# A decoder trunk in fp32: the mixer's input projection and the memory keys and values as three fp32r products of split operands

## The chip, the cores and the metric
The kernel runs on one core of one Trainium2 chip. The metric is the device time of one launch in microseconds (us). The core has TensorE (PE: matmuls, and PEld: its weight loads), VectorE (DVE), ScalarE (ACT), GpSimd (POOL) and SyncE (SP), which here only issues transfers. The engines run in parallel, each in its own written order, and are held together by semaphores alone.

## What is computed
One layer of a decoder over T = 576 tokens (512 of a prompt, 8 samples of 8) with 1024 channels: a block of four parallel mixers, cross-attention into 256 memory tokens, and a mixture of 16 experts, each followed by a layer norm. The change touches the mixer's input projection and the memory's keys and values:
```python
def mixer_block(x, conv_buf, h0, pool_buf, s0, pos0, lb, p):
    z = jnp.einsum('btd,de->bte', x, p['w_in']) + p['b_in']          # 1024 -> 9 * 512 + 4 * 1024
    u, v, yg, xb, c, q, f, i, go, gz = jnp.split(z, SPLIT_POINTS, axis=-1)
    ...
    o_d, s_new = hgrn2(q, f, i, go, s0, lb, p['hgrn_norm_g'])        # 4 heads of 128, a gated recurrence
    ...
def memory_kv(mem, wk, wv):
    k = jnp.einsum('bmd,de->bme', mem, wk).reshape(B, M, X_HEADS, X_HDIM)
    v = jnp.einsum('bmd,de->bme', mem, wv).reshape(B, M, X_HEADS, X_HDIM)
```
Nine groups of z have 512 columns each: u, v, yg, xb, c, q, f, i, go. The tenth, gz, is made later, in the merge.

## The kernel before
**Splitting.** An fp32 product runs on TensorE as two matmul instructions at a reduced rate. The merge and the experts use another form instead: each operand is split into a part that fp32r holds (hi, a copy) and the rest (lo = value - hi), and a product becomes three fp32r matmuls: hi x hi, hi x lo, lo x hi. In the kernel before, the input projection (but gz) and the memory's keys and values are still plain fp32.

**Order.** `mixer_steps` writes one list of steps, and every engine walks through it in that order, doing its own share of each step. A step is `("z", group, j, half)`, a product of a group of z; `("kv", c)`, 256 columns of the memory's keys (c below 4) or values; `("hgrn", what, h)`, one of 15 parts of head h of the recurrence: prep, keys, state, diag, lev0 to lev8, out, norm. The z and kv steps are spread evenly between the parts of the heads. Then come the other mixers, interleaved with units of the merge, which multiplies every branch by its gate (gz).

**z steps.** For u, yg, xb, c, q, f and go a step multiplies 128 columns of weights (stationary) with half of the tokens (288 columns): 8 products over the 1024 channels. The token-major groups i and v take one step for each of five token tiles (the fifth has 64 tokens), with 2 x 256 columns of weights moving. A kv step has 2 x 8 products with 256 moving columns. Weights come in pieces of 1 MB through a ring of six slots (`ring`, `weight_plan`, L197 and on; the loads are issued by SP as slots become free), so up to six pieces are loaded ahead. ScalarE copies each result out (`z_out`, `kv_out`), with bias and function.

**Heads.** In a level step (`lev n`) VectorE forms two differences of cumulated logs for level n (L1699, L1700), ScalarE their exponential (L826), and VectorE scales q and k by the exponential of level n-1 (L1713, L1714). TensorE then multiplies these (`level`), waiting for `hg_x` of the same step. VectorE masks and adds the product one step later (L1723, L1728). The keys step waits for scaled keys (L1650), the state step for masked values (L1661), the out step for the summed attention, the norm step for ScalarE's squares. VectorE has nothing to do in z and kv steps, ScalarE only the copy.

**Start.** For each tile VectorE makes the statistics and scaling of the first layer norm, TensorE transposes the tile, ScalarE copies it to `xT`, and TensorE makes i of the tile. Then memory, parameters and states are transposed, and the list goes on with q of head 0.

**End of the stage.** After the last z step ScalarE copies xT to `x_hi` (8 times 576 columns), and GpSimd (3) and VectorE (5) make `x_lo`. TensorE starts merge unit 0 once head 3 is done, all of x_lo is there, and GpSimd has split the first gate weights (L2278, L2280).

## Time and profile before
| | us |
|---|---|
| median of 3 runs (lowest, highest) | 1603.87 (1600.2, 1605.99) |
| the profiled execution | 1602.28 |
| its span, first to last instruction | 1600.5 |
| TensorE busy | 1426.1 |
| VectorE busy | 717.4 |
| ScalarE busy | 532.4 |
| GpSimd busy | 223.9 |
| mean granted TensorE clock | 0.953 of full speed |

The profile is one execution. Busy time counts instructions of an engine, overlapping ones once. A wait is idle time of an engine, put down to what ended it. The chain that ended last is followed back from the last instruction, at each step to what released it. "DMA to landing" is the time from the issue of a transfer until its data is there. The granted clock is 1.0 at 2.4 GHz and 0.5 at 1.2 GHz. All matmuls but the transposes show as line 1050, that of a helper; tiles tell them apart.

### The profile page before, as it was taken

To read this page: it belongs to the slowest core of one execution; us is meant where nothing else is said; L and a number is where in the kernel's file an instruction comes from. 1 tells how busy PE (TensorE), PEld (TensorE's weight loads), DVE (VectorE), ACT (ScalarE), POOL (GpSimd) and SP (SyncE) were. 2 spreads that over 40 slices of the span, in tenths; PEclk is the share of its full clock that TensorE was granted. 3 is DMA by queue.
4 is the path that set the end of the run, shared out by engine and by line. 5 is a ranking of instruction groups with operands and counts; after the bars stand their busy time and mean duration, and the time that the engine had idled before them with its cause. 6 is when DMAs were issued, how large, how long until landed. Compare 5 with 4: busy or idle time off the path is not lost.

```text
span 1600.5 us, 18578 instructions
## 1 busy us (share of the span) xinstructions
PE 1426.1 (89%) x7329; PEld 1177.0 (74%) x7329; DVE 717.4 (45%) x1059; ACT 532.4 (33%) x727; POOL 223.9 (14%) x207
## 2 busy tenths in 40 slices
PE   4989989899897769889899999998798599999996
PEld 3767868677685657778799987776587488888772
DVE  4015134142344546772111134023253789898865
ACT  1234321413513023431000100124401377877760
POOL 4200000000004323222233300001100100010011
PEclk9999999999998979999999999999998699999998
DMA  9523313222001122224422260023743399999974
GB/s 329 178 101 107 99 56 117 60 81 92 16 1 49 50 59 60 60 60 132 131 74 72 85 210 27 27 106 145 277 163 112 126 330 394 393 393 394 393 275 158
DMA packets 175091, 239.84 MB, mean 150 GB/s; under 512 B 6048, under 2 KB 108633, under 8 KB 174881
## 3 DMA queue, kind: packets, MB, share of 16 engines
q1 hardware_dynamic: 153776, 177.98, 32.9%
q0 software_dynamic: 14832, 52.57, 9.3%
q10 hardware_dynamic: 6401, 8.15, 1.6%
q8 instruction: 57, 0.93, 0.2%
q14 instruction: 25, 0.20, 0.0%
HBM read 214.08 MB, written 24.60 MB: 149 GB/s over the span
## 4 chain that ended last, share of the span: by engine, by line
PE 40%; DMA 5%; DVE 2%; SPq 2%; issue 2%; ACT 1%; POOL 0%; DVEq 0%; POOLq 0%; ACTq 0%
PE bank L1050 38%; DMA expert_weights<-in_e_wg_dram 2%; SPq L683 2%; DMA kv_k<-in_cache_mem_k_dram 1%; DMA gate_weights<-in_w_in_dram 1%; ACT kv_t L726 1%; PE bank L1471 1%; PE bank L1070 0%; DVE x_tok L2177 0%; DVE small L2167 0%; SPq L672 0%; DMA kv_v<-in_cache_mem_v_dram 0%; PE bank L1479 0%; DMA xg<-x_scratch,table 0%; DMA yb<-expert_rows,ints 0%
## 5 line engine op out<-in xcount | busy, mean ns | idle before, releaser
L1050 PE MATMUL bank<-xT,ring 128*128 128x288 f32 x1152 | 295.4, 417 | 0.0
L1050 PEld LDWEIGHTS bank<-xT,ring 128*128 128x128 f32 x1152 | 222.5, 195 | 63.0 <-issue 1.5
L1951 DVE TENSOR_TENSOR expert_weights_lo<-expert_weights,expert_weights_hi 128x2048 fp32r<-128x2048 f32 x96 | 218.1, 2287 | 39.4 <-ACT expert_weights_hi L974 39.0
L974 ACT ACTIVATE expert_weights_hi<-expert_weights 128x2048 fp32r<-128x2048 f32 x96 | 183.3, 1917 | 44.0 <-DMA expert_weights<-in_e_wg_dram 17.5
L1050 PE MATMUL bank<-x_hi,gate_weights_hi 128*128 128x288 f32 x512 | 168.6, 329 | 24.6 <-DVE ob L1739 11.9
L1050 PE MATMUL bank<-x_lo,gate_weights_hi 128*128 128x288 f32 x512 | 156.2, 305 | 0.0
L1050 PE MATMUL bank<-x_hi,gate_weights_lo 128*128 128x288 f32 x512 | 156.1, 305 | 0.0
L1050 PE MATMUL bank<-ob,branch_weights 128*128 128x288 f32 (+1 forms) x512 | 134.5, 406 | 0.0
L874 ACT ACTIVATE gate<-bank,pc 128x288 f32<-128x288 f32 x64 | 31.6, 500 | 283.0 <-PE bank L1050 271.6
L1050 PEld LDWEIGHTS bank<-x_hi,gate_weights_hi 128*128 128x128 f32 x512 | 102.2, 200 | 29.4 <-issue 12.9
L1050 PE MATMUL bank<-expert_weights_hi,xgT_hi 128*128 128x512 f32 x256 | 103.2, 403 | 6.1 <-DVE xgT_lo L2138 6.1
L1050 PEld LDWEIGHTS bank<-ob,branch_weights 128*128 128x128 f32 x512 | 93.4, 189 | 20.3
L1050 PEld LDWEIGHTS bank<-x_lo,gate_weights_hi 128*128 128x128 f32 x512 | 101.8, 199 | 2.5
L1050 PE MATMUL bank<-expert_weights_lo,xgT_hi 128*128 128x512 f32 x256 | 101.5, 396 | 0.0
L1050 PE MATMUL bank<-expert_weights_hi,xgT_lo 128*128 128x512 f32 x256 | 101.5, 396 | 0.0
L1900 DVE TENSOR_TENSOR prod<-gate,bank 128x288 f32<-128x288 f32 x48 | 21.7, 453 | 177.6 <-PE bank L1050 151.5
L1050 PEld LDWEIGHTS bank<-x_hi,gate_weights_lo 128*128 128x128 f32 x512 | 101.3, 198 | 0.0
L1050 PE MATMUL bank<-ring,xT 128*128 128x256 f32 (+1 forms) x320 | 75.6, 397 | 4.9 <-DMA ring<-in_w_in_dram 4.9
L2280 POOL TENSOR_TENSOR gate_weights_lo<-gate_weights,gate_weights_hi 128x1024 fp32r<-128x1024 f32 x32 | 78.4, 2451 | 4.2 <-POOL gate_weights_hi L2278 2.9
L2278 POOL CAST gate_weights_hi<-gate_weights 128x1024 fp32r<-128x1024 f32 x32 | 36.0, 1126 | 270.2 <-DMA gate_weights<-in_w_in_dram 270.2
L735 ACT ACTIVATE small<-small 128x1 f32<-128x1 f32 (+1 forms) x25 | 5.0, 202 | 205.1 <-DVE small L1595 174.8
L1050 PEld LDWEIGHTS bank<-ring,xT 128*128 128x128 f32 (+1 forms) x320 | 59.6, 189 | 18.0 <-DMA ring<-in_w_in_dram 5.3
(404 smaller groups left out, 2180.4 us busy)
## 6 DMA issues: line engine op xcount, KB each, us to landing
expert_weights<-in_e_wg_dram SPq DMA_DIRECT2D x32, 1024.0 KB, 13.4
expert_weights<-in_e_wu_dram SPq DMA_DIRECT2D x32, 1024.0 KB, 14.0
expert_weights<-in_e_wd_dram SPq DMA_DIRECT2D x32, 1024.0 KB, 13.6
gate_weights<-in_w_in_dram SPq DMA_DIRECT2D x32, 512.0 KB, 3.8
ring<-in_w_in_dram SPq DMA_DIRECT2D x24, 512.0 KB, 6.6
branch_weights<-in_w_branch_dram SPq DMA_DIRECT2D x32, 256.0 KB, 3.2
kv_k<-in_cache_mem_k_dram POOLq DMA_DIRECT2D x8, 1024.0 KB, 7.2
kv_v<-in_cache_mem_v_dram POOLq DMA_DIRECT2D x8, 1024.0 KB, 5.3
```

What stands on the lines that cost most here:

```text
L683: sp.dma_start(w_raw[n % RAW][:], piece_source(kind, e, part)).then_inc(w_landed[n % RAW], 16)
L726: act.activation(dst, ps[0:rows, cols[0]:cols[1]] if len(dst.shape) == 2 else ps[0:rows, cols[0]:cols[1]].rearrange("p (a b) -> p a b", a= ...
L735: act.activation(small[0:rows, o + 15:o + 16], small[0:rows, o + 14:o + 15], ACT.Sqrt).then_inc(ln_std, 1)
L874: act.activation(gate[:, b, :], bank[b][:, 0:HALF], ACT.Sigmoid, bias=pc[:, bass.ds(col, 1)]).then_inc(free[b], 1)
L974: act.activation(w_hi[n % HIS][:], w_raw[n % RAW][:], ACT.Copy).then_inc(w_hi_done, 1)
L1050: return pe.matmul(out, lhsT, rhs, start=start, stop=stop)
L1471: m = pe.transpose(ps[:, P * e:P * e + P], xg[:, u, P * c:P * c + P], ident)
L1900: dve.tensor_tensor(prod[:, half, :], gate[:, half, :], bank[nb][:, 0:HALF], ALU.mult).then_inc(free[nb], 1)
L1951: dve.tensor_tensor(w_lo[n % RAW][:], w_raw[n % RAW][:], w_hi[n % HIS][:].bitcast(F32), ALU.subtract).then_inc(w_lo_done, 1)
L2278: pool.tensor_copy(g_hi[d % 2][:], g_raw[d % 2][:]).then_inc(g_hi_done, 1)
L2280: pool.tensor_tensor(g_lo[d % 2][:], g_raw[d % 2][:], g_hi[d % 2][:].bitcast(F32), ALU.subtract).then_inc(g_lo_done, 1)
```

## The change
The z and kv steps use three fp32r products of split operands.
- **x**: while the tiles are transposed at the start, ScalarE copies each to `x_hi`, and VectorE makes `x_lo` from PSUM. `xT` is no longer written here, and the splitting at the end of the stage goes. The transposed memory is split in the same way into `mem_hi` and `mem_lo`.
- **Weights**: 52 pieces of 512 KB take the place of the 1 MB pieces: 128 columns x 1024 channels for the feature-major groups, 256 columns x 512 channels for i, v, keys and values (two pieces for a step). There are 4 buffers of raw pieces (`z_raw`; the rest `z_lo` is written over the raw piece) and 3 of hi parts (`z_hi`). SP loads piece n when the last step on piece n-4 is done. `z_done` names, for the step that ends piece n, piece n+3: at the end of that step ScalarE copies it (`z_weights_hi`, which waits for its load and for the step), and VectorE makes its rest at the same place of its order (`z_weights_lo`). TensorE waits for `z_lo_done` before it uses a piece.
- **Steps**: i and v now have two steps for each tile, 256 columns each, first halves of all tiles and then second halves. kv steps are placed anew. The new order of the stage, with * at a step that ends a piece (KV ends two):
```
0prep go0.0 go0.1* q1.0 q1.1* 0keys f1.0 f1.1* 0state KV0* 0diag go1.0 0lev0 0lev1 go1.1* 0lev2 KV1* 0lev3 go2.0 0lev4
go2.1* 0lev5 0lev6 go3.0 0lev7 go3.1* 0lev8 KV2* 0out xb0.0 0norm xb0.1* q2.0 q2.1* 1prep f2.0 f2.1* KV3* c0.0 1keys
c0.1* 1state xb1.0 1diag xb1.1* 1lev0 1lev1 KV4* 1lev2 c1.0 1lev3 c1.1* 1lev4 KV5* 1lev5 1lev6 xb2.0 1lev7 xb2.1* 1lev8
q3.0 1out q3.1* 1norm f3.0 f3.1* c2.0 2prep c2.1* KV6* xb3.0 xb3.1* 2keys KV7* 2state c3.0 2diag c3.1* 2lev0 yg0.0
2lev1 2lev2 yg0.1* 2lev3 u0.0 2lev4 u0.1* 2lev5 2lev6 yg1.0 2lev7 yg1.1* 2lev8 u1.0 2out u1.1* 2norm yg2.0 yg2.1* u2.0
3prep u2.1* yg3.0 yg3.1* u3.0 3keys u3.1* 3state v0.0 3diag v1.0 3lev0 v2.0 3lev1 3lev2 v3.0 3lev3 v4.0* 3lev4 v0.1
3lev5 v1.1 3lev6 3lev7 v2.1 3lev8 v3.1 3out v4.1* 3norm
```
- **GpSimd**: its bias sum of i, its loads and stores of the recurrence's states and its first gate weights are put into the step order; its three rests of x go.

```diff
 def mixer_steps():
 
-    steps = [("z", "i", t, 0) for t in range(NT)]
+    steps = [("z", "i", t, n) for n in range(2) for t in range(NT)]
     steps += [("z", g, 0, n) for g in ("q", "f") for n in range(2)]
-    rest = [("z", g, j, n) for g, j in z_units() for n in range(1 if g == "v" else 2)]
+    rest = [("z", g, j, n) for g, j in z_units() for n in range(2)] + [("z", "v", t, n) for n in range(2) for t in range(NT)]
     for c in range(8):
-        rest.insert(4 * c + 2, ("kv", c))
+        rest.insert(2 * ((3 * c + 2) // 2) + c, ("kv", c))
     for h in range(1, KW):
         at = 15 * h - 13
         rest[at:at] = [("z", g, h, n) for g in ("q", "f") for n in range(2)]
...
+Z_RAW, Z_HI = 4, 3
...
+        z_done = {}
+    for n, name in enumerate(z_chunks):
+        z_done.setdefault(z_last[name], []).append(n + Z_HI)
...
+            groups = {"u": GU, "yg": GY, "xb": GX, "c": GC, "q": GQ, "f": GF, "go": GO}
+            for n, name in enumerate(z_chunks):
+                if n >= Z_RAW:
+                    b, use = uses[z_last[z_chunks[n - Z_RAW]]]
+                    sp.wait_ge(full[b], use + 1)
...
+                sp.dma_start(z_part(z_raw[n % Z_RAW], name), src).then_inc(z_landed[n % Z_RAW], 16)
+                if n == 3:
                     sp.dma_start(cst[:, C_ID + P:], cst_in[:, C_ID + P:]).then_inc(ld_masks, 16)
...
+            def z_weights_hi(n):
+                act.wait_ge(z_landed[n % Z_RAW], 16 * (n // Z_RAW + 1))
+                if n >= Z_HI:
+                    b, use = uses[z_last[z_chunks[n - Z_HI]]]
+                    act.wait_ge(full[b], use + 1)
+                act.activation(z_hi[n % Z_HI][:], z_raw[n % Z_RAW][:], ACT.Copy).then_inc(z_hi_done, 1)
+
+            def next_weights(step):
+                for n in z_done.get(step_units(step)[0], ()):
+                    if n < len(z_chunks):
+                        z_weights_hi(n)
+
             for t in range(NT + 2):
                 if t < NT:
                     deviation(t, TILES[t])
+                if t < Z_HI:
+                    z_weights_hi(t)
                 if 1 <= t <= NT:
                     for s in range(2):
-                        copy_out(f"xT{t - 1}{'ab'[s]}", xT[:, 4 * s:4 * s + 4, (t - 1) * P:(t - 1) * P + TILES[t - 1]],
-                                 (0, 4 * TILES[t - 1]))
+                        ps, _ = arrived(act, f"xT{t - 1}{'ab'[s]}")
+                        rows = TILES[t - 1]
+                        act.activation(x_hi[:, 4 * s:4 * s + 4, (t - 1) * P:(t - 1) * P + rows],
+                                       ps[:, 0:4 * rows].rearrange("p (a b) -> p a b", a=4), ACT.Copy).then_inc(x_hi_done, 1)
                 if t >= 2:
                     z_out(("z", "i", t - 2, 0))
+            next_weights(("z", "i", NT - 1, 0))
+            for t in range(NT):
+                z_out(("z", "i", t, 1))
+            next_weights(("z", "i", NT - 1, 1))
             for k in range(4):
-                copy_out(f"memT{k}", memT[:, 2 * k:2 * k + 2, :], (0, 512))
+                ps, _ = arrived(act, f"memT{k}")
+                act.activation(mem_hi[:, 2 * k:2 * k + 2, :], ps[:, :].rearrange("p (a b) -> p a b", a=2),
+                               ACT.Copy).then_inc(mem_hi_done, 1)
             copy_out("par", pc[:, 0:PAR_N], (0, PAR_N))
...
-            for step in steps[NT:]:
+            for step in steps[2 * NT:]:
                 if step[0] == "z":
                     z_out(step)
-                    if step == ("z", "v", NT - 1, 0):
-
-                        for k in range(KD):
-                            act.activation(x_hi[:, k, :], xT[:, k, :], ACT.Copy).then_inc(x_hi_done, 1)
+                    next_weights(step)
                 elif step[0] == "kv":
                     kv_out(step[1])
+                    next_weights(step)
...
             def z_mm(step):
                 _, g, j, half = step
+                for part, name in enumerate(step_chunks(step)):
+                    w_hi, w_lo = z_weights(name)
+                    if g in ("i", "v"):
+                        rows = TILES[j]
+                        for k in range(KW):
+                            x = [t[:, KW * part + k, P * j:P * j + rows] for t in (x_hi, x_lo)]
+                            m = three(ps[0:rows, 0:256], x[0], x[1], w_hi[:, k, :], w_lo[:, k, :],
+                                      part == 0 and k == 0, part == 1 and k == KW - 1)
+                    else:
                         for k in range(KD):
-                            m = mm(ps[0:rows, 256 * c:256 * c + 256], xT[:, k, P * j:P * j + rows],
-                                   slot_k8(slot)[:, k, :], k == 0, k == KD - 1)
-                    m.then_inc(fu, 1)
-                    return
-                slot = arrived_chunk(step_chunks(step)[0])
-                at = P * (j % 2) if g == "go" else {"q": 0, "f": P, "xb": 0, "c": P, "yg": 0, "u": P}[g]
-                for k in range(KD):
-                    m = mm(ps[:, 0:HALF], slot_k8(slot)[:, k, at:at + P], xT[:, k, half * HALF:half * HALF + HALF],
-                           k == 0, k == KD - 1)
+                            x = [t[:, k, half * HALF:half * HALF + HALF] for t in (x_hi, x_lo)]
+                            m = three(ps[:, 0:HALF], w_hi[:, k, :], w_lo[:, k, :], x[0], x[1], k == 0, k == KD - 1)
                 m.then_inc(fu, 1)
 
+            def z_weights(name):
+                n = z_index[name]
+                pe.wait_ge(z_lo_done, n + 1)
+                return z_part(z_hi[n % Z_HI], name), z_part(z_lo[n % Z_RAW], name)
...
             def kv_mm(c):
                 ps, fu = acquire(pe, f"kv{c}")
+                parts = [z_weights(name) for name in step_chunks(("kv", c))]
                 for m2 in range(2):
-                    for k in range(KD):
-                        m = mm(ps[:, 256 * m2:256 * m2 + 256], memT[:, k, P * m2:P * m2 + P], slot_k8(slot)[:, k, :],
-                               k == 0, k == KD - 1)
+                    for part, (w_hi, w_lo) in enumerate(parts):
+                        for k in range(KW):
+                            x = [t[:, KW * part + k, P * m2:P * m2 + P] for t in (mem_hi, mem_lo)]
+                            m = three(ps[:, 256 * m2:256 * m2 + 256], x[0], x[1], w_hi[:, k, :], w_lo[:, k, :],
+                                      part == 0 and k == 0, part == 1 and k == KW - 1)
                 m.then_inc(fu, 1)
...
                     released(f"xT{t - 1}a")
                     released(f"xT{t - 1}b")
                     z_mm(("z", "i", t - 1, 0))
+            for t in range(NT):
+                z_mm(("z", "i", t, 1))
             pe.wait_ge(mem_landed, 16)
             for k in range(4):
...
-                            pe.wait_ge(x_lo_done, KD)
...
+            def z_weights_lo(n):
+                dve.wait_ge(z_hi_done, n + 1)
+                dve.tensor_tensor(z_lo[n % Z_RAW][:], z_raw[n % Z_RAW][:], z_hi[n % Z_HI][:].bitcast(F32),
+                                  ALU.subtract).then_inc(z_lo_done, 1)
+
+            def x_rest(t):
+                rows = TILES[t]
+                for s in range(2):
+                    ps, fr = arrived(dve, f"xT{t}{'ab'[s]}")
+                    dve.wait_ge(x_hi_done, 2 * t + s + 1)
+                    dst = (slice(None), slice(4 * s, 4 * s + 4), slice(t * P, t * P + rows))
+                    dve.tensor_tensor(x_lo[dst], ps[:, 0:4 * rows].rearrange("p (a b) -> p a b", a=4), x_hi[dst].bitcast(F32),
+                                      ALU.subtract).then_inc(fr, 1)
+
+            for t in range(NT + 2):
+                if t < NT:
+                    dve.wait_ge(x_in[t], 16)
+                    norm_stats(x_tok[0:TILES[t], t, :], TILES[t])
+                if t == 1:
+                    dve.wait_ge(ld_rows, 32)
+                if 1 <= t <= NT:
+                    norm_apply(t - 1, x_tok[0:TILES[t - 1], t - 1, :], lng, lnb, TILES[t - 1], ln_out)
+                if t >= 2:
+                    x_rest(t - 2)
+                if t < Z_HI:
+                    z_weights_lo(t)
+            for n in z_done[f"i{NT - 1}_0"] + z_done[f"i{NT - 1}_1"]:
+                z_weights_lo(n)
+            for k in range(4):
+                ps, fr = arrived(dve, f"memT{k}")
+                dve.wait_ge(mem_hi_done, k + 1)
+                dve.tensor_tensor(mem_lo[:, 2 * k:2 * k + 2, :], ps[:, :].rearrange("p (a b) -> p a b", a=2),
+                                  mem_hi[:, 2 * k:2 * k + 2, :].bitcast(F32), ALU.subtract).then_inc(fr, 1)
...
-            for step in steps:
-                if step[0] == "hgrn":
+            for step in steps[2 * NT:]:
+                if step[0] in ("z", "kv"):
+                    for n in z_done.get(step_units(step)[0], ()):
+                        if n < len(z_chunks):
+                            z_weights_lo(n)
+                elif step[0] == "hgrn":
                     hgrn(step[1], step[2])
-                elif step == ("z", "v", NT - 1, 0):
-                    for k in range(3, KD):
-                        dve.wait_ge(x_hi_done, k + 1)
-                        dve.tensor_tensor(x_lo[:, k, :], xT[:, k, :], x_hi[:, k, :].bitcast(F32), ALU.subtract).then_inc(x_lo_done, 1)
...
+                    released(f"{name}{t}_1")
...
-            for k in range(3):
-                pool.wait_ge(x_hi_done, k + 1)
-                pool.tensor_tensor(x_lo[:, k, :], xT[:, k, :], x_hi[:, k, :].bitcast(F32), ALU.subtract).then_inc(x_lo_done, 1)
+
+            def hgrn_states(what, h):
+                if what == "lev2":
+                    released(f"U{h}")
+                    pool.dma_start(o_hg_p[0, 0, h], s_pr[:, 3, :]).then_inc(hg_stored, 16)
+                elif what == "lev4":
+                    released(f"US{h}a")
+                    released(f"US{h}b")
+                    pool.dma_start(o_hg_s[0, :, h].rearrange("b k v -> k b v"), s_new[:]).then_inc(hg_stored, 16)
+                elif what == "norm" and h + 1 < KW:
+                    load_states(h + 1)
...
-            split_gate_weights(plain_wait, 0, 0)
+                if step[0] in ("z", "kv"):
+                    if step == ("z", "i", NT - 1, 1):
+                        add_bias(i_tok, bias_i, "i")
+                        load_states(0)
+                        pool.wait_ge(biased, 2)
...
+                    elif step == ("z", "v", NT - 1, 1):
+                        split_gate_weights(plain_wait, 0, 0)
+                elif step[0] == "hgrn":
+                    hgrn_states(step[1], step[2])
```

## Rows read from the trace of the kernel before
**Rows 1.** the page, share of each engine in the chain that ended last.
```profile
PE 40%; DMA 5%; DVE 2%; SPq 2%; issue 2%; ACT 1%; POOL 0%; DVEq 0%; POOLq 0%; ACTq 0%
```

**Rows 2.** waits from 70 to 495 us: who waited for whom, total us, times, longest.
```profile
PE bank L1152 <- DVE tmp L1650: 17.3, 4, 4.3
...
PE bank L1050 <- DVE tmp L1714: 10.1, 7, 2.4
```

**Rows 3.** timeline of TensorE: start us, us, engine, line, operation, tiles, shape, count.
```profile
72.77 31.31 PE L1050 MATMUL bank<-xT,ring 128*128 128x288 f32 x128
...
149.25 7.07 PE L1050 MATMUL bank<-ring,memT 128*128 128x256 f32 x32
156.16 1.31 PE L1050 MATMUL bank<-tmp 128*128 128x128 f32 x10
...
763.67 0.29 PE L1050 MATMUL bank<-x_lo,gate_weights_hi 128*128 128x288 f32 x1
...
766.60 0.29 PE L1050 MATMUL bank<-x_hi,gate_weights_lo 128*128 128x288 f32 x1
```

**Rows 4.** timelines of ScalarE and VectorE: copies, rests, a scaling [idle before <-releaser].
```profile
129.86 0.60 ACT L726 ACTIVATE kv_stage<-bank 128x512 f32<-128x512 f32 x1 [10.75 <-PE bank L1050]
...
148.56 0.50 ACT L763 ACTIVATE ob<-bank,pc 128x288 f32<-128x288 f32 x1 [5.78 <-PE bank L1050]
...
1301.72 1.91 ACT L974 ACTIVATE expert_weights_hi<-expert_weights 128x2048 fp32r<-128x2048 f32 x1
...
1298.51 2.28 DVE L1951 TENSOR_TENSOR expert_weights_lo<-expert_weights,expert_weights_hi 128x2048 fp32r<-128x2048 f32 x1
...
1308.18 0.68 DVE L2143 TENSOR_TENSOR hT_lo<-bank,hT_hi 128x512 fp32r<-128x512 f32 x1
...
140.99 0.43 DVE L1713 TENSOR_TENSOR tmp<-q_all,tmp 128x256 f32<-128x256 f32 x1 [1.89 <-ACT tmp L826]
141.33 0.42 DVE L1714 TENSOR_TENSOR tmp<-tmp 128x256 f32<-128x256 f32 x1
```

**Rows 5.** start of the kernel (timeline), and DMA issues: KB each, us to landing.
```profile
18.92 1.41 DVE L1592 BATCH_NORM_STATS2 small<-x_tok 128x6 f32<-128x512 f32 x2
...
22.07 1.29 DVE L1604 SCALAR_TENSOR_TENSOR x_tok<-x_tok,small,lnb 128x1024 f32<-128x1024 f32 x1
...
70.60 0.29 PE L1125 MATMUL bank<-cst,par 109*128 109x109 f32 x1 [1.11 <-ACT memT L726]
...
gate_weights<-in_w_in_dram SPq DMA_DIRECT2D x32, 512.0 KB, 3.8
ring<-in_w_in_dram SPq DMA_DIRECT2D x24, 512.0 KB, 6.6
...
ring<-in_w_in_dram SPq DMA_DIRECT2D x1, 1024.0 KB, 16.1
```

**Rows 6.** timeline of TensorE behind three idle times.
```profile
141.80 1.46 PE L1050 MATMUL bank<-tmp 128*128 128x128 f32 x8 [2.44 <-DVE tmp L1714]
143.06 5.46 PE L1050 MATMUL bank<-xT,ring 128*128 128x288 f32 x16
...
240.36 1.16 PE L1050 MATMUL bank<-tmp 128*128 128x128 f32 x8 [1.01 <-DVE tmp L1714]
241.36 4.05 PE L1050 MATMUL bank<-xT,ring 128*128 128x288 f32 x16
...
775.44 0.58 PE L1050 MATMUL bank<-x_hi,gate_weights_hi 128*128 128x288 f32 x1 [6.61 <-POOL gate_weights_lo L2280]
...
780.37 0.44 PE L1050 MATMUL bank<-x_hi,gate_weights_lo 128*128 128x288 f32 x1
```

**Rows 7.** timeline of GpSimd and TensorE ahead of the first merge unit.
```profile
499.70 2.73 POOL L2280 TENSOR_TENSOR gate_weights_lo<-gate_weights,gate_weights_hi 128x1024 fp32r<-128x1024 f32 x1
...
505.29 0.61 PE L1050 MATMUL bank<-x_hi,gate_weights_hi 128*128 128x288 f32 x1 [11.88 <-DVE ob L1739]
```

**Rows 8.** busy us of each engine from 480 to 520 us, granted clock, DMA share, GB/s.
```profile
480.00:520.00 40.00, 28.12 (x148) 23.08 (x147) 16.59 (x16) 13.62 (x22) 16.63 (x18) 0.83 0.17 48
```

116 lines of the change are left out of this document (53 added, 63 removed).

## The prediction
> **What bounds the kernel now.** I read the chain that ended last first: 40% of the span is TensorE, far ahead of every other engine [rows 1]. Then the waits of the stretch that the change rewrites, from 72.8 us (first q product) to 493 us (last head's norm): TensorE waits for VectorE at two places only, 4 times 4.3 us before the transposed keys and 7 times 10.1 us together before level products [rows 2]. Everything else there is matmul time, so today the stage is as long as its products. VectorE and ScalarE have much idle time in it, but TensorE takes its steps in a written order, and each level product waits for what VectorE makes in the same step.
>
> **1. Cheaper products (gain).** A fp32 product shows as two matmuls. 128 of them with 288 columns take 31.31 us, 0.2446 each, so a step of 8 products (16) takes 3.91 us [rows 3]. The merge already uses the three-product form: from the 2nd to the 24th of a unit 2.93 us pass, 22 intervals of 0.133; 24 take 3.20. There are 56 such steps (7 groups x 4 x 2 halves): 56 x 0.71 = **-39.8 us**. With 256 columns, 32 take 156.16 - 149.25 = 6.91 us now (0.216 each; 48 new ones replace them). No row has the split form with 256 columns. Its bounds are 0.118 (0.133 x 256/288) and 0.133 (something other than columns limits); I take 0.122, since fp32 nearly follows columns (0.216 against 0.2446). 8 memory steps and 5 v tiles: 13 x (6.91 - 5.86) = **-13.7 us** (ends -6.9 and -16.2).
>
> The Trainium skill ("TensorE: Matmul & The Clock Gate", Back-to-back issue gap) gives N/2.4 + 2.5 ns for a warm matmul, 0.122 us at 288 columns where the rows show 0.133. By it the 56 steps would gain another 56 x 24 x 0.011 = 15 us (an estimate from the page); the measured spacing decides.
>
> **2. Start.** VectorE now also makes two rests of each x tile (512 wide, 0.68 each [rows 4]) and three rests of weights, and the first of these stands ahead of the first tile's scaling. A rest or copy of 1024 columns lies between those of 512 and 2048: VectorE 0.68 and 2.28 give 1.21, ScalarE 0.60 and 1.91 give 1.04 [rows 4]. The first 1 MB of weights lands at 3.3 + 16.1 = 19.4 us [rows 5]; its first half at perhaps 17, so rest 0 is ready at 19.3. Behind it VectorE has 4 statistics (1.8), 5 scalings (2 x 1.28 and 0.15: 2.7), 5 pairs of x rests (1.3), 2 weight rests: 29.6 us, to 49. Then i of tile 4 (2.9), copy and rest of the fourth piece, which may be made only now (2.7), five second halves (14.6): 69.3; today 67.5 (70.60 less its idle 1.11 and some 2 of memory transposes [rows 5]). The piece after next waits for a load issued at that moment (4.5), its copy and rest (2.25), and the four memory rests stand behind it on VectorE (2.7), for which TensorE waits before its small transposes (2.2, from 70.60 to 72.77): q starts at 81 to 82 instead of 72.77 [rows 3, 5]. **+9 us** (5 to 14).
>
> **3. The new waits (loss).** This is the decisive term. ScalarE's copy of piece n+3 stands behind the output copy of the step that ends piece n, and waits for that step. VectorE's rest stands at the same place of the order, ahead of the head's next work. Until now VectorE did that work while TensorE was in the z step; now it can't begin until the z step has ended, and TensorE's next instruction waits for it. Nothing covers this chain: output copy 0.04 + 0.50, hi 1.04, handover 0.1, rest 1.21, then the level's two differences and two scalings (pairs start 0.34 apart and end 0.42 later [rows 4]) 1.46, handover 0.05: **4.4 us**. Behind a memory step two pieces are remade, and the second one's load is issued only when that step ends: 0.1 + landing 4.5 (between 3.8 and 6.6 [rows 5]) + 1.04 + 0.1 + 1.21 + 1.5 = **8.4 us**. Going through the new order step by step:
> - closing step right before a level product: head 0 levels 2 and 5, head 1 level 4, head 2 levels 3 and 5, head 3 level 4: 6 x 4.4 = 26.4
> - memory step right before one: head 0 level 3, head 1 levels 2 and 5: 3 x 8.4 = 25.2
> - level 1, where both first levels' VectorE work is late: head 0 (memory step 0, 10.1 of chain less 4.5 of products) 5.6; head 1 5.4; head 2, with 3.2 us of a half step between, 1.9: 12.9
> - state products, for masked values (0.68) behind the rest, less the 1.1 that goes first: heads 0, 1 and 3 2.45 each, head 2 behind a memory step 6.6: 14.0
> - keys, on top of their 4.3: 1.2, 2.2, 1.5, 0: 4.9
> - output product, heads 1 and 2: 1.8 and 1.5: 3.3
> - levels with no step before them: 8.0, in place of today's 10.1: -2.1
>
> Where a first half stands between (3.2 us and the level's 1.1 against VectorE's 2.9: 1.44 of masking and adding, 1.46), nothing waits. Sum **+84.6 us** (75 to 95). The pieces themselves aren't late: each is made two pieces ahead.
>
> **4. The clock.** After an idle time of 2.44 us the next two groups take 1.46 and 5.46 us, against 1.16 and 4.05 after one of 1.01 us: a part of them ran at the lower level of 1.2 GHz, and 1.7 us are lost; after 6.61 us 20 intervals take 4.93 us instead of 2.66, 2.3 us lost [rows 6]. Of my list 15 idle times are above 2 us, one is new at the start, two are there today: 14 x 1.7 (the two rows that I have: 1.7 and 2.3), and 0.6 more for ten long ones: **+30 us** (15 to 60).
>
> **5. End of the stage.** The eight copies and eight rests of x go (they are made at the start). TensorE now idles 11.88 us to 505.29 [rows 7]. GpSimd's split of the first gate weights, which ends at 502.4 and had three x rests ahead of it, is late next and then waits for its load: **-3.9 us** (-2 to -5). GpSimd's stores and loads only move with the heads; its bias sum of i (5 x 1.3) now follows the last i step, but is asked for first by head 0's state, 30 us later: nothing, and if that cover went, 6 us.
>
> **Sum** against the profiled execution's own 1602.28 us (span 1600.5; the median of the runs is 1603.87, 0.1% above): 9 - 53.5 + 84.6 + 30 - 3.9 = +66.2, **1668.5 us**.
>
> **Rivals.** (a) *The clock stays low for much of the stage.* From 480 to 520 us, where TensorE is busy 28.12 of 40, the mean granted clock is 0.83 [rows 8]. The stage has 420.6 - 27.4 of waits - 53.5 = 340 us of products; at 0.83 they lose 70, about 10 of which are lost today: +60 in place of +30, 1698.5. For it: some 20 idle times above 2 us within about 480 us, half of them above 4. Against: after each one full speed came back within 5 us. Much the same would follow from the Trainium skill ("TensorE: Matmul & The Clock Gate", A second HAM failure mode), which tells of short idles between groups of matmuls that make the clock swing. (b) *Faster: the rests stay hidden.* If VectorE's level work were ahead of TensorE by more than the 4.4 us chain, as its 10.1 us in 7 waits could suggest, only the first, second and last terms remain: 1602.3 + 9 - 53.5 - 3.9 = 1554. It decides from the point where waits and clock together cost less than 48 us, that is where under 42% of my 114 reach TensorE. Against it: the order is fixed, and the z step's end is the first link. (c) *Light form:* loads land in 3.8, 256 columns take 0.118, the clock costs half: 6 - 56 + 77 + 15 - 5 = +37, 1639. The change can hardly fail to be what it says: its form runs in the merge at 0.133 now.
>
> **How the numbers follow.** Forecast as summed 0.66; (a) 0.18; (c) 0.10; (b) 0.06. A measurement of this kernel tells about 0.3%, 5 us, from no change. Only (b) is faster: 0.05, with 0.02 for a middle case that lands within 0.3%; slower 0.93. The range takes in (a) with 14 us of start and landing on top, and (c) with the low ends of its waits: 1628 to 1712.
>
> **What would show it.** Right: in the waits TensorE for VectorE at the level products grows from 10 to some 65 us, nine or more single waits are above 4 us, those behind memory steps about 8; ScalarE waits for the load of a mixer piece behind memory steps; z steps take 3.2 us; q starts near 82; from the first merge unit on, all is shifted and unchanged. Wrong: if VectorE's rests run while TensorE is in the z step that frees them; if split products with 288 columns need 0.15 or more; or if memory steps are followed by no longer waits than others.

## The result, and the profile after

The changed kernel takes 1671.74 us, the median of four runs (1670.47 to 1673.51), against 1602.24 us for the kernel before (1600.2 to 1605.99), run beside it. The ratio estimated from the single runs is 1.0446, 95% interval 1.0427 to 1.0465 (the two medians alone give 1.0434). The forecast was 1668.5 us, in a range of 1628 to 1712. The profiled execution took 1673.51 us (span 1671.7), 71.2 more than the profiled one before.

The page of the changed kernel, the share of each engine in the chain that ended last, and two of its groups (busy us, mean ns, then idle us just before them and what ended it):

```profile
PE 39%; DMA 6%; DVE 2%; issue 2%; ACT 1%; SPq 1%; POOL 0%; DVEq 0%; POOLq 0%; ACTq 0%
...
L1663 DVE TENSOR_TENSOR mixer_weights_lo<-mixer_weights,mixer_weights_hi 128x1024 fp32r<-128x1024 f32 x52 | 64.0, 1230 | 265.1 <-ACT mixer_weights_hi L800 265.0
...
L1086 PE MATMUL bank<-tmp 128*128 128x128 f32 (+1 forms) x248 | 48.4, 355 | 66.1 <-DVE tmp L1787 66.1
```

By the chain almost nothing has changed against [rows 1]. The two groups tell more. VectorE makes the 52 rests in 64.0 us, but sits idle 265 us until a copy of ScalarE releases one: it isn't short of time, it stands still with a rest at the head of its queue. And TensorE is idle 66.1 us before level products.

Waits of TensorE from 75 to 560 us in the changed kernel (total us, times, longest), beside which [rows 2] are to be read:

```profile
PE bank L1086 <- DVE tmp L1787: 66.1, 18, 8.1
...
PE bank L1200 <- DVE tmp L1723: 21.2, 4, 6.2
...
PE bank L1086 <- DVE vm L1734: 13.9, 4, 6.4
...
PE bank L1173 <- DVE mem_lo L1692: 7.4, 1, 7.4
...
PE bank L1086 <- DVE att L1801: 3.2, 2, 1.7
...
PE bank L1086 <- DVE mixer_weights_lo L1663: 1.8, 1, 1.8
```

Level products 10.1 to 66.1 us, keys 17.3 to 21.2, masked values (`vm`) 0 to 13.9, output product (`att`) 0 to 3.2. One piece is late, by 1.8. Without the memory's 7.4, which lies ahead of the first q product, the stage has 106.2 us of waits where it had 27.4.

One such wait, link by link: the timeline of the changed kernel behind memory step 1 (start us, us, engine, line, operation, tiles, shape, count [idle before <-releaser]):

```profile
165.96 0.92 SPq L648 DMA_DIRECT2D mixer_weights<-in_x_wk_dram  x2
165.97 0.60 ACT L741 ACTIVATE kv_stage<-bank 128x512 f32<-128x512 f32 x1 [9.22 <-PE bank L1086]
...
167.08 1.06 ACT L800 ACTIVATE mixer_weights_hi<-mixer_weights 128x1024 fp32r<-128x1024 f32 x1 [0.52 <-ACT kv_stage L741]
168.24 1.23 DVE L1663 TENSOR_TENSOR mixer_weights_lo<-mixer_weights,mixer_weights_hi 128x1024 fp32r<-128x1024 f32 x1 [10.16 <-ACT mixer_weights_hi L800]
169.83 1.06 ACT L800 ACTIVATE mixer_weights_hi<-mixer_weights 128x1024 fp32r<-128x1024 f32 x1 [1.69 <-DMA mixer_weights<-in_x_wk_dram]
170.92 1.23 DVE L1663 TENSOR_TENSOR mixer_weights_lo<-mixer_weights,mixer_weights_hi 128x1024 fp32r<-128x1024 f32 x1 [1.46 <-ACT mixer_weights_hi L800]
172.06 0.42 DVE L1772 TENSOR_TENSOR tmp<-tmp 128x256 f32<-128x256 f32 x1
...
173.07 0.42 DVE L1787 TENSOR_TENSOR tmp<-tmp 128x256 f32<-128x256 f32 x1
...
173.54 2.08 PE L1086 MATMUL bank<-tmp 128*128 128x128 f32 x8 [7.61 <-DVE tmp L1787]
```

The memory step's products end at 165.9. Then, with TensorE idle: the load of the second piece is issued (165.96), the output copy, the first copy and its rest, the second copy once its load has landed (169.83, 3.9 us after the issue), its rest, four operations of the level, and only at 173.54 the level products. VectorE was idle for 10.16 us before the first rest; the level's operations needed nothing of the rests ahead of them. They only stood behind them.

The granted clock of the stage, kernel before and kernel after (from:to, us, busy us of TensorE, weight loads, VectorE, ScalarE and GpSimd, clock, DMA share, GB/s):

```profile
72.77:493.40 420.63, 393.28 (x1814) 315.27 (x1812) 131.62 (x274) 136.50 (x204) 8.50 (x11) 0.97 0.25 76
```

```profile
82.00:566.60 484.60, 378.38 (x2469) 359.42 (x2468) 183.75 (x319) 181.90 (x253) 8.50 (x11) 0.85 0.21 64
```

From q's start to the first merge unit the stage has become 61.9 us longer (494.38 against 432.52, from the starts at 81.99 and 576.37 below and [rows 3, 7]). Behind it nothing changes: 1095.3 us from the first merge unit to the end of the span, 1095.2 before.

### The profile page after: what moved, and what is told of

Read it like the earlier page. It is cut to its first block, busy times and chain, and to the rows that moved or that the text cites. A ratio compares the mean times of both kernels' runs of the same rounds, so it can differ in the third digit from the quotient of the medians.

```text
span 1671.7 us, 20253 instructions
## 1 busy us (share of the span) xinstructions
PE 1406.3 (84%) x8065; PEld 1221.6 (73%) x8065; DVE 777.5 (47%) x1120; ACT 582.7 (35%) x781; POOL 218.9 (13%) x204
## 4 chain that ended last, share of the span: by engine, by line
PE 39%; DMA 6%; DVE 2%; issue 2%; ACT 1%; SPq 1%; POOL 0%; DVEq 0%; POOLq 0%; ACTq 0%
PE bank L1086 37%; DMA expert_weights<-in_e_wg_dram 2%; DMA kv_k<-in_cache_mem_k_dram 1%; DMA gate_weights<-in_w_in_dram 1%; SPq L698 1%; PE bank L1518 1%; PE bank L1403 1%; PE bank L1111 0%; DVE x_tok L2250 0%; DVE small L2240 0%; ACT kv_t L741 0%; DMA kv_v<-in_cache_mem_v_dram 0%; PE bank L1526 0%; DMA xg<-x_scratch,table 0%; ACT xgT_hi L1055 0%
## 5 line engine op out<-in xcount | busy, mean ns | idle before, releaser
L1663 DVE TENSOR_TENSOR mixer_weights_lo<-mixer_weights,mixer_weights_hi 128x1024 fp32r<-128x1024 f32 x52 | 64.0, 1230 | 265.1 <-ACT mixer_weights_hi L800 265.0
L1086 PE MATMUL bank<-x_hi,mixer_weights_hi 128*128 128x288 f32 x448 | 147.5, 329 | 1.8 <-DVE mixer_weights_lo L1663 1.8
L1086 PE MATMUL bank<-x_lo,mixer_weights_hi 128*128 128x288 f32 x448 | 143.1, 319 | 0.0
L1086 PE MATMUL bank<-x_hi,mixer_weights_lo 128*128 128x288 f32 x448 | 142.4, 318 | 0.0
L1086 PE MATMUL bank<-tmp 128*128 128x128 f32 (+1 forms) x248 | 48.4, 355 | 66.1 <-DVE tmp L1787 66.1
L1086 PEld LDWEIGHTS bank<-x_hi,mixer_weights_hi 128*128 128x128 f32 x448 | 95.9, 214 | 5.3 <-issue 4.4
L1086 PEld LDWEIGHTS bank<-x_lo,mixer_weights_hi 128*128 128x128 f32 x448 | 95.8, 214 | 0.0
## 6 DMA issues: line engine op xcount, KB each, us to landing
expert_weights<-in_e_wu_dram SPq DMA_DIRECT2D x32, 1024.0 KB, 13.9
expert_weights<-in_e_wd_dram SPq DMA_DIRECT2D x32, 1024.0 KB, 13.2
```

Of the source, the lines that this page charges most:

```text
L1086: return pe.matmul(out, lhsT, rhs, start=start, stop=stop)
L1663: dve.tensor_tensor(z_lo[n % Z_RAW][:], z_raw[n % Z_RAW][:], z_hi[n % Z_HI][:].bitcast(F32), ALU.subtract).then_inc(z_lo_done, 1)
```

## The experiments

The theory: the copies and rests stand in ScalarE's and VectorE's queues right behind the step that frees their buffer, and so ahead of the work of the next level; it is their place and not their amount that costs, and each idle time of TensorE costs again in clock. The rivals: VectorE simply has too much to do; or the clock is lowered by the new products themselves, whatever the idle times are. The runs were made in two groups, the first four and the last three; the kernel before ran beside each group, at 1600.13 and 1602.77 us (medians of nine runs). The changed kernel was not run again beside them, so a difference from its 1671.74 us carries the 1 to 3 us by which such groups differ.

### Only the rests moved

VectorE's rest of a piece is made later: behind the level work that follows the freeing step, ahead of the next step with weight products, and for a memory step's second piece two steps on. ScalarE's copies stay.

```diff
+def piece_places(later):
...
+        at = freed
+        if later and freed >= 2 * NT:
+            at = max(freed + (2 if pair else 0), lowest)
+            while at + 1 < first[order[n]] and steps[at + 1][0] not in ("z", "kv"):
+                at += 1
+            at = min(at, first[order[n]] - 1)
...
-                if step[0] in ("z", "kv"):
-                    for n in z_done.get(step_units(step)[0], ()):
-                        if n < len(z_chunks):
-                            z_weights_lo(n)
-                elif step[0] == "hgrn":
+                for n in z_places.get(at - 1, ()):
+                    if at > 2 * NT:
+                        z_weights_lo(n)
...
+                if step[0] == "hgrn":
```

> The changed kernel, with VectorE's weight rests at another place of its order alone: a rest whose place was right ahead of a head's step now stands behind it, ahead of the next z or kv step; the second rest behind a memory step stands two steps later. ScalarE's copies stay where they were. Theory (the chain output copy, weight copy, rest, level work stands uncovered in the written order): TensorE's waits for the level scalings fall from 66 us to about 25 (what is left is ScalarE's: its second weight copy still waits for a load and holds the exponential back), those for masked values from 14 to 0, for the out products from 3 to 0, for the keys 21 stays near 20; with the clock that comes back (20 to 25 us of the 40 lost) the time is near 1589 (1575 to 1605). Rival (the 64 us of rests are simply more work for VectorE, or the split products themselves lower the clock): the same work at another place changes nothing, 1665 to 1675.

Measured: 1592.47 us (1591.03 to 1593.95), 0.9951 times the kernel before (0.9934 to 0.9967): 79 us less than the changed kernel, with the same 52 rests. Waits of TensorE, same columns and stretch as above:

```profile
PE bank L1112 <- DVE tmp L1813: 27.9, 12, 5.9
...
PE bank L1226 <- DVE tmp L1749: 21.0, 4, 6.0
PE bank L1112 <- DVE mixer_weights_lo L1689: 7.6, 3, 5.4
```

Level waits fell from 66.1 to 27.9 us, those for masked values and the output product are gone. What is left before levels is ScalarE's copy, still in its old place. New are late pieces; the longest, in the timeline of TensorE and VectorE:

```profile
218.36 0.55 PE L1112 MATMUL bank<-mixer_weights_hi,mem_hi 128*128 128x256 f32 x1 [5.38 <-DVE mixer_weights_lo L1689]
```

```profile
214.81 0.76 DVE L1733 SCALAR_TENSOR_TENSOR tmp<-f_all,tmp 128x576 f32<-128x576 f32 x1 [10.11 <-ACT tmp L877]
215.60 1.36 DVE L1734 TENSOR_TENSOR_SCAN tmp<-cst,tmp 128x576 f32<-128x576 f32 x1
216.99 2.36 DVE L1689 TENSOR_TENSOR mixer_weights_lo<-mixer_weights,mixer_weights_hi 128x1024 fp32r<-128x1024 f32 x2
```

Here two rests stand behind the preparation of the next head, whose first operations wait 10.11 us for ScalarE. The same trap at another place: moved too far. Counted against the changed kernel, waits fell by 49.9 us (38.2 levels, 13.9 masked values, 3.2 output product, 0.2 each at keys and memory, less 5.8 for late pieces) and the first merge unit starts 80.3 us earlier (496.05 instead of 576.37). So some 30 us came without a wait of their own; the clock of the stage rose from 0.85 to 0.92 (82 to 491 us).

### The copies moved as well

```diff
+            for at, step in enumerate(steps):
+                for n in z_places.get(at - 1, ()):
+                    if at > 2 * NT:
+                        z_weights_hi(n)
```

This in ScalarE's loop, and its call behind the freeing step dropped, on top of the edit above.

> As e1_rests_later, and ScalarE's weight copies at the same later places. Theory: now the exponentials aren't held back by a copy that waits for its load either; the level waits fall to 8 to 15 us, keys to 17 or 18 as in the kernel before, all waits together to about 30; the clock loss to some 8 us over the kernel before. Working: 1602.3 + 9 start - 55 products - 2 end + 3 waits + 6 clock = 1563 (1550 to 1580), that is faster than the kernel before by 2 to 3%. Rival (work or products cost by themselves): 1660 to 1675.

Measured: 1585.16 us (1582.26 to 1591.81), ratio 0.9909 (0.9876 to 0.9942). The direction holds, the size misses by 22 us and lies outside the range that was expected (1550 to 1580).

```profile
PE bank L1115 <- DVE tmp L1816: 19.4, 14, 3.3
PE bank L1229 <- DVE tmp L1752: 17.5, 4, 4.5
PE bank L1115 <- DVE mixer_weights_lo L1692: 10.2, 4, 4.4
```

These are 47.1 us of waits where about 30 were expected, 10.2 of them for pieces that came late, mostly behind a head's preparation or before its keys. These 17 us are the larger part of the miss; what is left of the stage, some 5 us, goes to the clock. No level wait is above 3.3 us any more.

### The rests on GpSimd

The last 45 of the 52 rests are made by GpSimd, in the original order; VectorE has none in the stage.

```diff
+            def z_weights_lo(n):
+                pool.wait_ge(z_lo_done, n)
+                pool.wait_ge(z_hi_done, n + 1)
+                pool.tensor_tensor(z_lo[n % Z_RAW][:], z_raw[n % Z_RAW][:], z_hi[n % Z_HI][:].bitcast(F32),
+                                   ALU.subtract).then_inc(z_lo_done, 1)
```

> The changed kernel, with the rests of pieces 7 to 51 made by GpSimd at the places where VectorE made them; ScalarE's copies unchanged. A rest takes GpSimd some 2.4 us in place of 1.23. Theory of the order: VectorE's level work is free of the chain, as in e1_rests_later, so the time comes out within 1% of that run, 1580 to 1610, with level waits of 20 to 30 us. Rival (amount of work on VectorE): this one would gain and e1_rests_later would not. Second rival (GpSimd's slower rests come too late for TensorE): TensorE waits for rests at z steps, 1620 to 1680.

Measured: 1606.8 us (1606.04 to 1609.01), ratio 1.0043 (1.0029 to 1.0058), 65 us less than the changed kernel but 14 more than with VectorE's rests well placed. A group of its page, its level waits, and GpSimd and VectorE at one of them, with the same operation of VectorE in the kernel with only the rests moved:

```profile
L2356 POOL TENSOR_TENSOR mixer_weights_lo<-mixer_weights,mixer_weights_hi 128x1024 fp32r<-128x1024 f32 x45 | 109.6, 2436 | 288.7 <-ACT mixer_weights_hi L800 288.5
```

```profile
PE bank L1086 <- DVE tmp L1787: 37.5, 12, 7.5
```

```profile
160.76 2.34 POOL L2356 TENSOR_TENSOR mixer_weights_lo<-mixer_weights,mixer_weights_hi 128x1024 fp32r<-128x1024 f32 x1 [0.31 <-ACT mixer_weights_hi L800]
161.16 2.22 DVE L1786 TENSOR_TENSOR tmp<-q_all,tmp 128x256 f32<-128x256 f32 x1 [5.28 <-ACT tmp L864]
```

```profile
161.22 0.43 DVE L1812 TENSOR_TENSOR tmp<-q_all,tmp 128x256 f32<-128x256 f32 x1 [1.27 <-ACT tmp L890]
```

That VectorE's load is not the cause was shown by the first experiment, where the same 64 us of rests stay on VectorE and 79 us are gained. This kernel can't show it by itself, because it brings a cost of its own: a scaling on VectorE that starts while GpSimd makes a rest does not end before that rest does, 2.22 us at 161.16 instead of 0.43. From 82 to 510 us 17 operations of VectorE last 1.6 to 2.2 us longer than others of their form, all of them beside a rest on GpSimd, 32 us together. So the 37.5 us of level waits (27.9 with the rests moved) are ScalarE's copies and this. Late rests (2.44 us each on GpSimd, 1.23 on VectorE) delay products by only 4.9 us.

### The waits filled with products

The order of the changed kernel, but TensorE makes 1 to 7 needless products of 512 columns into the bank it has already taken, before those waits that were long. What they write is overwritten.

```diff
+            def fill_wait(ps, what, h):
+                for _ in range(fill.get((what, h), 0)):
+                    mm(ps[:, :], cst[:, C_MASK:C_MASK + P], cst[:, C_MASK:C_MASK + 512], True, True)
```

> The changed kernel in its own order, with 3 to 7 needless fp32 products of constants (512 columns, 0.85 us each at full clock) ahead of each long wait for the keys and the level scalings, into the bank that the next product overwrites. They fill about three quarters of each wait and lie on nobody else's way. Theory (the clock falls because of the new idle times, some 40 us lost against 10 to 16 before): the granted clock of the stage rises from 0.86 to about 0.95 and the time falls by 20 to 35 us, to 1637 to 1652, although the chain before each level product is as long as it was. Rival (the split products or VectorE's load lower the clock, or the clock costs nothing): the time stays at 1668 to 1680.

Measured: 1650.19 us (1647.75 to 1655.15), ratio 1.0323 (1.0301 to 1.0345): 21.6 us less than the changed kernel, with more products and nothing moved. TensorE behind memory step 1, and the windows of the stage:

```profile
159.64 6.17 PE L1086 MATMUL bank<-cst 128*128 128x512 f32 x14
167.44 1.16 PE L1086 MATMUL bank<-tmp 128*128 128x128 f32 x8 [1.63 <-DVE tmp L1808]
```

```profile
82.00:549.00 467.00, 410.76 (x2604) 357.88 (x2604) 184.12 (x320) 185.30 (x257) 8.51 (x11) 0.93 0.23 69
```

At the same place the level takes 1.16 us instead of the 2.08 above, and the clock of the stage is 0.93 instead of 0.85. The chain on the other engines is as long as it was (7.92 us from the start of the memory step's last product to the level, 7.89 in the changed kernel). So 21.6 us are clock, brought about by the idle times and not by the new products, which are the same here. Not all of it is new: the four filled waits for keys are in the kernel before as well, where 32 products behind the first of them take 9.05 us, against 8.03 elsewhere. By a count of the products behind these four waits, some 2 to 3 of the 21.6 us had been lost before the change too (an estimate).

### Only the second piece of memory steps moved

The copy and rest of a memory step's second piece are made up to two steps later; all others stay.

```diff
+        if later and freed >= 2 * NT and pair:
+            at = max(min(freed + 2, first[order[n]] - 3), freed)
```

> The changed kernel, with one thing moved: the second of the two pieces that a memory step frees is copied and made up (ScalarE and VectorE) up to two steps later; every other piece keeps its place. Theory (behind a memory step the load of that second piece, issued only when the step ends, is the longest link): the waits right behind memory steps fall from 7.6, 7.7 and 8.1 us to about 5.1 (copy 0.6, store 0.4, weight copy 1.05, rest 1.23, level work 1.5), the one for masked values of head 2 from 6.4 to 3.7; the other waits of 4.1 to 4.3 stay. 12 us less of waits and 1 to 3 of clock: 1658 (1652 to 1664). Rival (it is the length of ScalarE's and VectorE's queue, not the load): both copies and rests are still made, so no more than 3 us are gained, 1668 or more.

Measured: 1672.06 us (1668.68 to 1677.24), ratio 1.0428 (1.0411 to 1.0444), no gain against the changed kernel, a miss. The timeline (ScalarE's and VectorE's pieces, TensorE's levels) shows why:

```profile
164.64 1.06 ACT L824 ACTIVATE mixer_weights_hi<-mixer_weights 128x1024 fp32r<-128x1024 f32 x1 [0.52 <-ACT kv_stage L765]
165.80 1.23 DVE L1690 TENSOR_TENSOR mixer_weights_lo<-mixer_weights,mixer_weights_hi 128x1024 fp32r<-128x1024 f32 x1 [9.49 <-ACT mixer_weights_hi L824]
...
168.42 2.07 PE L1113 MATMUL bank<-tmp 128*128 128x128 f32 x8 [4.93 <-DVE tmp L1814]
...
175.03 1.05 ACT L824 ACTIVATE mixer_weights_hi<-mixer_weights 128x1024 fp32r<-128x1024 f32 x1
176.18 1.23 DVE L1690 TENSOR_TENSOR mixer_weights_lo<-mixer_weights,mixer_weights_hi 128x1024 fp32r<-128x1024 f32 x1 [6.49 <-ACT mixer_weights_hi L824]
...
178.87 1.73 PE L1113 MATMUL bank<-tmp 128*128 128x128 f32 x8 [4.27 <-DVE tmp L1814]
```

The wait behind the memory step fell as expected, from 7.61 to 4.93 us (and 7.71 and 8.10 at the other two to 5.20 and 5.12). But the moved piece now stands right ahead of another level, behind a half step, which had no wait before and now has 4.27. Level waits together are 67.1 us in 20 waits, against 66.1 in 18. The stage is a little shorter all the same: waits for keys and masked values fall by 1.8 and 3.1 us, and the first merge unit starts at 572.57 instead of 576.37. In the times, which spread over 9 us, this doesn't show. A move gains only if the new place is not itself right ahead of a dependent step.

### The memory's rests first

At the start, the pieces of the last i steps are split behind the memory's copies and rests, not ahead of them.

```diff
-            next_weights(("z", "i", NT - 1, 1))
...
+            next_weights(("z", "i", NT - 1, 1))
...
-            for n in z_done[f"i{NT - 1}_0"] + z_done[f"i{NT - 1}_1"]:
+            for n in z_done[f"i{NT - 1}_0"]:
...
+            for n in z_done[f"i{NT - 1}_1"]:
+                z_weights_lo(n)
```

> The changed kernel, with one thing moved: pieces 5 and 6 are copied and made up behind the transposed memory and the parameters, not ahead of them. Theory: the 7.4 us for which TensorE waits for the memory's rests before its parameter transposes shrink to about 1.5, q of head 0 starts at 75 to 76 us instead of 82, and all of it reaches the end: 1665 (1662 to 1668). Rival (pieces 5 and 6 are then late for f and go of head 0, and TensorE gives it back there): no gain, 1670 to 1673.

Measured: 1667.36 us (1661.44 to 1669.06), ratio 1.0393 (1.0373 to 1.0413), 4.4 less than the changed kernel. TensorE's wait for the memory's rests, in the changed kernel and here:

```profile
78.29 0.41 PE L1173 MATMUL bank<-cst,par 109*128 109x109 f32 x1 [7.39 <-DVE mem_lo L1692]
```

```profile
73.53 0.28 PE L1173 MATMUL bank<-cst,par 109*128 109x109 f32 x1 [2.64 <-DVE mem_lo L1692]
```

q starts at 76.83 instead of 81.99, 5.2 us earlier, and the first merge unit at 570.65 instead of 576.37. That the gain reaches the end is seen in the profile; the difference of the medians, 4.4 us, is smaller than the spread of these runs.

### All places together

Pieces later on both engines, but never past a head's preparation and never as late as right before their use; the memory's rests first; the first three pieces one tile later at the start; and the load of the output weights behind the first gate weights.

```diff
+            if pair:
+                at = max(min(freed + 2, first[order[n]] - 3), freed)
+            at = max(at, lowest)
+            while at + 1 < first[order[n]] - 1 + (steps[at][0] == "z") and steps[at + 1][0] == "hgrn" and steps[at + 1][1] != "prep":
+                at += 1
...
-                if t < Z_HI:
-                    z_weights_lo(t)
+                if 1 <= t <= Z_HI:
+                    z_weights_lo(t - 1)
...
-            load(0, [(slot_k8(chunks[0][1]), w1024(w_out, 0))])
...
+                    if (i, d) == (0, 1):
+                        load(0, [(slot_k8(chunks[0][1]), w1024(w_out, 0))])
```

> e2_both_later with four more places changed: no piece is put off past a prep step or to right before its use (in e2 memory steps 3 and 7 waited 4.4 and 2.9 us for rests behind a head's prep or keys); the memory's rests stand first, as in e6; the first three weight pieces are made one tile later, so that the first tile's scaling does not wait for a weight load; the load of the first output weights stands behind the first gate weights. Working from e2's 1585: 7 us and 1.7 of clock for the two late rests, 6.5 for the memory, 4.5 for the first tile, 2 for the gate weights: 1563 (1555 to 1575), 2.3% under the kernel before. Rival (the gains at the start only move the wait to the loads of pieces 4 to 6): 1572 to 1582.

Measured: 1559.09 us (1556.82 to 1561.02), ratio 0.973 (0.9717 to 0.9744). This beats both kernels. Its waits, and TensorE at the start of q and of the first merge unit:

```profile
PE bank L1118 <- DVE tmp L1821: 19.4, 14, 3.3
PE bank L1232 <- DVE tmp L1757: 17.5, 4, 4.5
...
PE bank L1118 <- DVE mixer_weights_lo L1695: 2.8, 2, 1.8
```

```profile
72.20 0.61 PE L1118 MATMUL bank<-x_hi,mixer_weights_hi 128*128 128x288 f32 x1
...
463.68 0.61 PE L1118 MATMUL bank<-x_hi,gate_weights_hi 128*128 128x288 f32 x1 [7.62 <-DVE ob L1846]
```

Against the kernel with both moved (its first merge unit starts at 487.81), late pieces fell from 10.2 to 2.8 us, q starts as early as before the change (4.6 us earlier than the 76.83 of the sixth experiment, which puts this on the later first pieces; 4.5 had been expected), and the last norm to the first merge unit takes 8.8 instead of 10.8 us. The stage from q to the first merge unit is 391.5 us, 41.0 shorter than in the kernel before. That adds up: 54.9 us of products less (below), 12.3 of waits more (39.7 against 27.4), 4.4 less at its end (8.8 against 13.2), and some 6 us over, with a clock of 0.94 instead of 0.97. Why the end gained: the first gate weights, issued ahead of the output weights, are there 4.1 us after their issue (455.07 to 459.16; 6.7 in the changed kernel). What the new limits on the places inside the stage give by themselves was not tried alone.

## Why the prediction was right

It was right in its cause and near in its sum: +71.2 us between the profiled executions where +66.2 stood. That it is as near is in part luck: the clock was forecast 10 us too small and the waits 6 us too large. Term by term:

| term | forecast, us | measured, us |
|---|---|---|
| products | -53.5 | -54.9 |
| start of q | +9 | +9.2 |
| waits in the stage | +84.6 | +78.8 |
| clock | +30 | +40.2 (the remainder) |
| end of the stage | -3.9 | -2.2 |
| sum | +66.2 | +71.1 |

Since the clock is taken as the remainder of the stage, the measured sum adds up by construction; an independent count of it is given below.

**Products.** The split form with 288 columns is spaced 0.133 us, as in the merge. With 256 columns, which no row before showed, 31 intervals from 161.94 to 165.65 give 0.1197, less than the 0.122 taken: 56 x 0.71 + 13 x 1.16 = 54.9. The Trainium skill ("TensorE: Matmul & The Clock Gate", Back-to-back issue gap) gives columns / 2.4 + 2.5 ns for an isolated warm matmul, and says that in a stream with weight loads both set the spacing. So its formula was no forecast for this kernel, where every product has a weight load; the trace has some 13 ns on top of the columns, and the 15 us that the page's formula would have added did not come.

**Start.** q starts at 81.99; forecast were 81 to 82. The wait of 7.39 us for `mem_lo`, behind two pieces, is what the sixth experiment shortens.

**Waits.** Of the six closing steps right ahead of a level, forecast at 4.4 us each, the waits are 4.13, 4.34, 4.28, 4.21, 4.34 and 4.15, in order of time. Of the three memory steps they are 7.61, 7.71 and 8.10, where 8.4 stood: the mis-sized part is the landing of the second piece, whose copy starts 3.9, 4.0 and 4.2 us after the issue instead of 4.6. Level 1 has 5.05, 5.14 and 1.84 (5.6, 5.4, 1.9), masked values 2.50 three times and 6.42 (2.45, 6.6), the output product 1.69 and 1.54 (1.8, 1.5). The keys grew by 4 us together instead of 4.9. The levels with no step before them wait 5.2 us in all where 8.0 stood, the largest single difference. "The pieces themselves aren't late" was wrong at one place: at 372.5 TensorE waits 1.83 us for a rest that stands behind a head's preparation. That is small here and grows to 5.4 us in the first experiment, where pieces are moved that way.

**Clock.** This is the term that was too small. Taken as what is left of the stage, 61.9 - 78.8 + 2.2 + 54.9 = 40.2 us. The price of 1.7 for each idle time came from one of 2.44 us [rows 6]. After a wait above 4 us the next level takes up to 2.08 us (1.05 undisturbed) and the next z step 4.0 to 5.7 (3.3 at full speed): 2 to 3 lost. Twelve such waits are new (16 less the keys' four), which makes some 30. The rest lies behind other waits: the first q step runs at the lower level until 86.5, behind the 7.39 us for the memory (2.2 us lost; before the change q started at full speed), the wait of 1.83 us at 372.54 costs 1.6, one of the waits for masked values (258.72) 1.7, and the longer waits for keys some 4 more than before. A count over the whole stage agrees: the weight products stand 33 us further apart in sum than at full-speed spacing and the levels take 13 us more, some 46 to 50 with keys and states, against some 13 in the kernel before (estimates from the timelines). Rival (a) was +60 for this term, so the measured 40 lie between it and the forecast. It took its clock from a row [rows 8] and applied it to all products; with the 0.85 of the stage the same working would still give 340 x (1 / 0.85 - 1) - 10 = 50. The mean clock overstates the loss, for a part of the time at the lower level is idle time. Full speed came back after each wait. What an experiment shows is 21.6 us, nearly all of it new, in the kernel with the filled waits.

**End.** The first merge unit follows the last norm by 10.9 us instead of 13.2. The x rests are gone from GpSimd, as forecast, but the load that it waits for has become late. SyncE, GpSimd and TensorE of the changed kernel:

```profile
565.64 0.37 SPq L632 DMA_DIRECT2D ring<-in_w_out_dram  x1
566.05 0.58 SPq L659 DMA_DIRECT2D gate_weights<-in_w_in_dram  x1
```

```profile
572.81 1.04 POOL L2353 CAST gate_weights_hi<-gate_weights 128x1024 fp32r<-128x1024 f32 x1 [52.97 <-DMA gate_weights<-in_w_in_dram]
573.93 2.33 POOL L2355 TENSOR_TENSOR gate_weights_lo<-gate_weights,gate_weights_hi 128x1024 fp32r<-128x1024 f32 x1
```

```profile
576.37 0.58 PE L1086 MATMUL bank<-x_hi,gate_weights_hi 128*128 128x288 f32 x1 [9.73 <-issue]
```

SyncE issues 1 MB of output weights right ahead of the first gate weights, and these take 6.7 us to 572.8. The order of the two is the same as before the change, but there the output weights had been issued long ago, at 386.09; now their slot of the ring is free only when the last v step is done. The forecast had the gate weights wait for their load, but not this load ahead of them.

**Rival (b)**, that the rests stay hidden, fell in the kernel as changed. The last experiment comes near to it, for there most rests are hidden. That its 1559 us lie only 5 above the 1554 of the rival's sum is chance in part: the start has lost its 9 us, which the rival still had, and 12.3 us of waits and some 6 of clock are left, which it had not. Nothing about the rests forbids the gain; the order of the queues did.

## What to carry to other kernels

When an engine takes its work in a written order, ask of each helper operation that is added what stands right behind it and whether that is what the busy engine wants next: here 4.2 us of TensorE were lost at each such place, with VectorE less than half busy, and the same operations a step or two later gained 79 to 87 us. Put refills behind the dependent work and ahead of the next long step, but not behind anything that itself waits for another engine, and see first that the new place doesn't stand ahead of another dependent step. Count a wait at more than its length: removing 49.9 us of waits brought the first merge unit 80.3 us forward. And look at what the helper's new engine does to its neighbours before moving work there: beside GpSimd's rests an operation of 0.43 us on VectorE took 2.22.

## What the runs showed of the hardware

**Spacing of split products.** Three sizes follow one line: 0.120 us at 256 columns, 0.133 at 288 and, in the expert stage of the changed kernel, 13 intervals in 2.96 us, 0.228 at 512:

```profile
1449.83 0.39 PE L1086 MATMUL bank<-expert_weights_hi,xgT_hi 128*128 128x512 f32 x1
...
1452.79 0.39 PE L1086 MATMUL bank<-expert_weights_lo,xgT_hi 128*128 128x512 f32 x1
```

That is the columns at 2.4 GHz (0.107, 0.120, 0.213) and 13 to 14 ns for each product.

**The clock after a wait.** After the wait of 4.13 us at 156.80 products are spaced as at 1.2 GHz (0.21 us at 256 columns) until 161.7, then as at 2.4 GHz (0.12):

```profile
159.11 0.41 PE L1086 MATMUL bank<-mixer_weights_hi,mem_lo 128*128 128x256 f32 x1
159.32 0.41 PE L1086 MATMUL bank<-mixer_weights_hi,mem_hi 128*128 128x256 f32 x1
```

After 1.63 us of waiting behind the fill products nothing was lost. Of the three waits of 2.50 us for masked values in the changed kernel, those at 128.18 and 514.04 show no loss, while behind the one at 258.72 the next z step starts at the lower level and loses 1.7 us, as much as after 2.44 us at another place [rows 6]; what tells them apart stayed open.

**GpSimd and VectorE side by side.** Seen in the kernel with the rests on GpSimd alone (lines above): from 82 to 510 us, each of the 20 operations of VectorE that start more than 0.3 us before the end of a rest that the timeline shows singly ends only behind that rest, 0.1 to 1.1 us later; all of them read their operands from buffers. Operations that read a bank, at 362.98 and 366.53 beside a group of two rests, take as long as elsewhere (two in 1.29 and 0.94 us).
